# Decode attention: keys of both batches first, then the values of both

### What does this kernel compute?

```python
# decode, for each of 8 samples with 4 new tokens, 8 query heads over 2 key/value heads
o_cmp, p_cmp = attend_shared(q, kc, vc, dist, mask, table)        # compressed keys of the past
idx, ok = select_blocks(jnp.sum(p_cmp, axis=2), q_pos, n_slc)     # 16 blocks of 64, by the sums of p_cmp
o_slc = slc_sample(q, k_slc, v_slc, idx, ok, q_pos, cache_k_slc, cache_v_slc, layer, page_table, table)
o_win, ... = win_sample(q, k_win, v_win, cache_k_win, cache_v_win, q_pos, past_len, table)
o = g_nsa[0] * o_cmp + g_nsa[1] * o_slc + g_nsa[2] * o_win
# each branch: p = exp(s - max(s)) / sum(...), o = p @ v
```

### Which lines change?

The order becomes: keys of batch 0, keys of batch 1, values of batch 0, values of batch 1, for the gathers, the window loads and TensorE. The tiles Ss, Sw, Sc and scs exist once per batch, two of them laid over parts of kT. The selected softmax of batch 0 is cut into steps: its bias and selection stand on VectorE ahead of batch 1's first scores, its maximum ahead of group 4 of batch 1, its exponentials on ScalarE behind group 5, its scaling ahead of group 7. The selected softmax of batch 1 stands behind the copies of batch 0's turned weights. To make room, the first 32 of the 40 tiles of turned weights are laid over kt, where the turned keys lie, so these copies wait for the last scores of both batches.

```diff
-        Ss = sb("Ss", [P, W])
-        Sw = sb("Sw", [P, WIN + NS])
-        Sc = sb("Sc", [P, 256])
-        wt = sb("wt", [P, NTL, P])
-        kt = e.qT[:, :, :].rearrange("p r t -> p (r t)")[:, 0:8 * 512].rearrange("p (s x) -> p s x", s=8)
+        NWK = 32
+        Ss = [sb(f"Ss{b}", [P, W]) for b in range(NBAT)]
+        Sw = [sb("Sw", [P, WIN + NS]), e.kT[:, 1, 256:256 + WIN + NS]]
+        Sc = [sb("Sc", [P, 256]), e.kT[:, 1, 0:256]]
+        wt_end = sb("wt_end", [P, NTL - NWK, P])
+        kt_flat = e.qT[:, :, :].rearrange("p r t -> p (r t)")[:, 0:8 * 512]
+        kt = kt_flat.rearrange("p (s x) -> p s x", s=8)
+        wt_front = kt_flat.rearrange("p (t x) -> p t x", x=P)
+        wt = lambda t: wt_front[:, t, :] if t < NWK else wt_end[:, t - NWK, :]
...
+            for n in range(M, 2 * M):
+                sp.wait_ge(keys_turned, n - M + 1)
+                window(n, kwin, window_keys_landed, e.cache_k_win)
             for n in range(M):
                 window(n, vwin, window_values_landed, e.cache_v_win)
             for n in range(M, 2 * M):
-                sp.wait_ge(keys_turned, n - M + 1)
-                window(n, kwin, window_keys_landed, e.cache_k_win)
...
-                b, kv, half, m = x // 16, x // 8 % 2, x // 4 % 2, x % 4
-                if kv:
-                    pool.wait_ge(keys_turned, KG * b + M * (4 * half + 4) + m + 1)
-                elif b:
-                    pool.wait_ge(values_read, 8 * (b - 1) + 4 * half + m + 1)
+                kv, b, half, m = x // 16, x // 8 % 2, x // 4 % 2, x % 4
+                if 8 <= x < 24:
+                    pool.wait_ge(keys_turned, KG * ((x - 8) // 8) + M * (4 * half + 4) + m + 1)
+                elif x >= 24:
+                    pool.wait_ge(values_read, 4 * half + m + 1)
...
-                        x = 16 * b + (y - 1) // 4 * 4 + m
+                        x = 8 * b + (y - 1) // 4 * 4 + m
...
+            for b in range(NBAT):
                 if b:
                     pe.wait_ge(outputs_kept, b)
-                pe.wait_ge(selection_step, 4 * b + 4)
+                pe.wait_ge(selection_step[1], 2)
...
-                            x = 16 * b + 8 + 4 * half + m
+                            x = 16 + 8 * b + 4 * half + m
...
+            def softmax(b, i, s):
+                act.wait_ge(maxima_done[b], i + 1)
+                act.activation(s, s, ACT.Exp, bias=st[:, b, i:i + 1], accum_out=st[:, b, 3 + i:4 + i]).then_inc(exps_done[b], 1)
+
+            def keep_turned(b):
+                for y in range(0, NG, 2):
+                    act.wait_ge(weights_turned, NG * b + y + 1)
+                    copy_turned(lambda d, s: act.activation(d, s, ACT.Copy), b, y).then_inc(turned_kept_act, 1)
...
+                    if b and y == 5:
+                        softmax(0, 2, Ss[0][:, :])
+            act.wait_ge(scores_done, 2 * GRP)
+            keep_turned(0)
+            softmax(1, 2, Ss[1][:, :])
+            act.wait_ge(values_done, 1)
+            keep_turned(1)
...
+            def tail_bias(b):
                 dve.wait_ge(scores_kept, GRP * (b + 1))
-                dve.wait_ge(selection_step, 4 * b + 3)
-
-                last = Ss[:, PAST // 2:PAST].rearrange("p (s c) -> p s c", c=P)[:, :, P - 8:P]
+                last = Ss[b][:, PAST // 2:PAST].rearrange("p (s c) -> p s c", c=P)[:, :, P - 8:P]
                 link(tt(last, last, e.btail[:, :].rearrange("p (c s) -> p s c", s=CHK), ALU.add))
-                for half in range(2):
-                    v = Ss[:, half * PAST // 2:(half + 1) * PAST // 2].rearrange("p (s j c) -> p s j c", s=CHK, c=4)
-                    k = scs[:, half * 32:half * 32 + 32].unsqueeze(1).unsqueeze(3).to_broadcast([P, CHK, 32, 4])
-                    ins = tt(v, v, k, ALU.add)
-                    link(ins)
-                dve.sem_inc(selection_step, 1)
-                top(2, Ss[:, :])
-                weights(b, 2, Ss[:, :])
+
+            def selected(b, half):
+                v = Ss[b][:, half * PAST // 2:(half + 1) * PAST // 2].rearrange("p (s j c) -> p s j c", s=CHK, c=4)
+                k = scs[b][:, half * 32:half * 32 + 32].unsqueeze(1).unsqueeze(3).to_broadcast([P, CHK, 32, 4])
+                link(tt(v, v, k, ALU.add))
...
+            for b in range(NBAT):
+                first_scores(b)
+                keep_keys(b, 0)
+                block_sums(b)
+                keep_keys(b, 1)
+                evac(b, 0)
+                window_bias(b)
+                keep_keys(b, 2)
+                evac(b, 1)
+                select(b)
+                keep_keys(b, 3)
+                evac(b, 2)
+                weights(b, 1, Sw[b][:, :])
+                for y in range(4, GRP):
+                    if b and y == 4:
+                        top(0, 2, Ss[0][:, :])
+                    if b and y == 7:
+                        weights(0, 2, Ss[0][:, :])
+                    keep_keys(b, y)
+                    evac(b, y - 1)
+                evac(b, GRP - 1)
+                if b == 0:
+                    tail_bias(0)
+                    selected(0, 0)
+                    selected(0, 1)
+            dve.wait_ge(scores_done, 2 * GRP)
+            keep_turned(0)
+            tail_bias(1)
+            selected(1, 0)
+            selected(1, 1)
+            top(1, 2, Ss[1][:, :])
+            weights(1, 2, Ss[1][:, :])
+            outputs(0)
+            keep_turned(1)
+            outputs(1)
```

More of the change, by code:

```diff
@@ L1789, in stage_decode @@
         sc = sb("sc", [P, NBK + 1])
-        scs = sb("scs", [P, NBK + 1])
+        scs = [sb(f"scs{b}", [P, NBK + 1]) for b in range(NBAT)]
         m8 = sb("m8", [P, 8])
-        st = sb("st", [P, 8])
+        st = sb("st", [P, NBAT, 8])
         ring_landed = [sem(f"ring_landed{i}") for i in range(NR)]
@@ L1795, in stage_decode @@
         window_values_landed = [sem(f"window_values_landed{i}") for i in range(M)]
-        first_scores_done, first_scores_kept, blocks_summed, selection_step, keys_turned, keys_kept_act, keys_kept_dve, scores_done, scores_kept, maxima_done, exps_done, weights_scaled, weights_turned, turned_kept_act, turned_kept_dve, values_read, window_values_read, values_done, outputs_kept = (
-            sem(n) for n in ("first_scores_done", "first_scores_kept", "blocks_summed", "selection_step", "keys_turned", "keys_kept_act", "keys_kept_dve", "scores_done",
-                             "scores_kept", "maxima_done", "exps_done", "weights_scaled", "weights_turned", "turned_kept_act", "turned_kept_dve", "values_read", "window_values_read", "values_done", "outputs_kept"))
+        (first_scores_done, first_scores_kept, blocks_summed, keys_turned, keys_kept_act, keys_kept_dve, scores_done, scores_kept, weights_turned,
+         turned_kept_act, turned_kept_dve, values_read, window_values_read, values_done, outputs_kept) = (sem(n) for n in (
+            "first_scores_done", "first_scores_kept", "blocks_summed", "keys_turned", "keys_kept_act", "keys_kept_dve", "scores_done", "scores_kept",
+            "weights_turned", "turned_kept_act", "turned_kept_dve", "values_read", "window_values_read", "values_done", "outputs_kept"))
+        selection_step, maxima_done, exps_done, weights_scaled = ([sem(f"{n}{b}") for b in range(NBAT)] for n in (
+            "selection_step", "maxima_done", "exps_done", "weights_scaled"))
         rows_kept, rows_turned = sem("rows_kept"), sem("rows_turned")
@@ L1815, in _ @@
                 window(n, kwin, window_keys_landed, e.cache_k_win)
-            for n in range(M):
-                window(n, vwin, window_values_landed, e.cache_v_win)
             for n in range(M, 2 * M):
@@ L1820, in _ @@
                 window(n, kwin, window_keys_landed, e.cache_k_win)
+            for n in range(M):
+                window(n, vwin, window_values_landed, e.cache_v_win)
             for n in range(M, 2 * M):
@@ L1876, in turn @@
                     if t < TWIN:
-                        pe.wait_ge(weights_scaled, 3 * b + 1)
-                        src = Sc[:, t * P:(t + 1) * P]
+                        pe.wait_ge(weights_scaled[b], 1)
+                        src = Sc[b][:, t * P:(t + 1) * P]
                     elif t < TSLC:
-                        pe.wait_ge(weights_scaled, 3 * b + 2)
+                        pe.wait_ge(weights_scaled[b], 2)
                         a = (t - TWIN) * P
-                        src = Sw[:, a:min(a + P, WIN + NS)]
+                        src = Sw[b][:, a:min(a + P, WIN + NS)]
                     else:
-                        pe.wait_ge(weights_scaled, 3 * b + 3)
+                        pe.wait_ge(weights_scaled[b], 3)
                         a = (t - TSLC) * P
-                        src = Ss[:, a:min(a + P, W)]
+                        src = Ss[b][:, a:min(a + P, W)]
                     mm = pe.transpose(bank[y % 4][0:src.shape[1], (t % 4) * P:(t % 4 + 1) * P], src, e.ident)
@@ L1907, in _ @@
                         pe.wait_ge(blocks_summed, b + 1)
```

(79 more changed lines are left out.)

### What did one profiled run look like?

How to read it: one execution, slowest core, us unless ns; L and a number is a source line. 1 busy time by engine, 2 the same in 40 slices (tenths; PEclk the granted TensorE clock), 3 DMA queues, 4 the chain that set the end, 5 groups by cost and what they waited for, 6 DMA issues and landing times. The chain is left out here.

```text
span 2382.0 us, 32849 instructions
## 1 busy us (share of the span) xinstructions
PE 2141.6 (90%) x13512; PEld 1807.2 (76%) x13512; DVE 867.7 (36%) x1680; ACT 712.9 (30%) x1485; POOL 531.8 (22%) x506
## 2 busy tenths in 40 slices
PE   6694969987998899976679999999999999999998
PEld 4453635545554567754479999999999999999997
DVE  1647001104442677735541111545313413412424
ACT  2420300002331577743342223333202312311313
POOL 0280000011111566431212222212222221221220
PEclk8876779998999799987889999999999999999999
DMA  8102152315441332235731111311111111111121
GB/s 328 16 1 50 65 116 40 116 37 202 167 177 28 88 85 64 59 134 224 296 120 51 45 45 45 110 43 43 47 45 45 45 45 45 45 45 45 45 62 73
DMA packets 212868, 201.48 MB, mean 85 GB/s; under 512 B 37326, under 2 KB 194998, under 8 KB 204064
## 3 DMA queue, kind: packets, MB, share of 16 engines
q1 hardware_dynamic: 200926, 131.40, 18.9%
q0 software_dynamic: 9216, 67.11, 7.4%
q10 hardware_dynamic: 2578, 0.88, 0.2%
HBM read 177.62 MB, written 21.58 MB: 84 GB/s over the span
## 5 line engine op out<-in xcount | busy, mean ns | idle before, releaser
L2122 PE MATMUL ps<-tail,tail 128*128 128x356 f32 (+2 forms) x2304 | 755.9, 328 | 9.6 <-POOL tail L2520 9.6
L2124 PE MATMUL ps<-tail,tail 128*128 128x356 f32 (+2 forms) x2304 | 750.0, 326 | 0.0
L2123 PE MATMUL ps<-tail,tail 128*128 128x356 f32 (+2 forms) x2304 | 748.1, 325 | 0.0
L2122 PEld LDWEIGHTS ps<-tail,tail 128*128 128x128 f32 x2304 | 435.1, 189 | 12.3 <-POOL tail L2520 9.8
L2520 POOL TENSOR_TENSOR tail<-tail,tail 128x1024 fp32r<-128x1024 f32 x96 | 232.3, 2420 | 936.2 <-ACT tail L2367 936.2
L2123 PEld LDWEIGHTS ps<-tail,tail 128*128 128x128 f32 x2304 | 435.1, 189 | 2.5
L2124 PEld LDWEIGHTS ps<-tail,tail 128*128 128x128 f32 x2304 | 435.3, 189 | 0.0
L2367 ACT ACTIVATE tail<-tail 128x1024 fp32r<-128x1024 f32 x96 | 101.1, 1053 | 319.5 <-PE ps L2124 314.3
L2551 DVE SCALAR_TENSOR_TENSOR tail<-ps,mod,tail 128x346 f32<-128x346 f32 (+2 forms) x120 | 68.7, 573 | 344.3 <-PE ps L2124 335.0
L1625 POOL TENSOR_SCALAR pr<-pr,row_reciprocals,gT 128x640 f32<-128x640 f32 (+7 forms) x128 | 98.7, 781 | 115.8 <-DVE row_reciprocals L1744 114.2
L1259 PE MATMUL ps<-xT,w1T 128*128 128x512 f32 (+1 forms) x288 | 120.8, 576 | 0.0
(11 more groups left out here) (441 smaller groups left out, 2681.5 us busy)
## 6 DMA issues: line engine op xcount, KB each, us to landing
tail<-in_w_ff SPq DMA_DIRECT2D x64, 512.0 KB
wada_late<-in_w_ada SPq DMA_DIRECT2D x32, 512.0 KB, 4.0
wada<-in_w_ada SPq DMA_DIRECT2D x4, 2048.0 KB, 11.7
tail<-in_w_in SPq DMA_DIRECT2D x16, 512.0 KB
x_keep<-xT SPq DMA_DIRECT2D x1, 4224.0 KB
h_keep<-hT SPq DMA_DIRECT2D x1, 4224.0 KB
tail<-x_keep SPq DMA_DIRECT2D x1, 4224.0 KB, 13.0
xrow<-in_x_prompt SPq DMA_DIRECT2D x8, 512.0 KB, 6.7
```

What stands on the lines that cost most here:

```text
L2122: pe.matmul(out, whi[:, kw, :], xlo(kx), start=(i == 0), stop=False)
L2123: pe.matmul(out, wlo[:, kw, :], xhi(kx), start=False, stop=False)
L2124: mm = pe.matmul(out, whi[:, kw, :], xhi(kx), start=False, stop=(i == n - 1))
```

### How fast was the old version?

| what | value |
|---|---|
| measured time, median of three | 2383.9 us (2379.55 to 2388.23) |
| the profiled execution | 2383.85 us, span 2382.0 us |
| granted TensorE clock, mean | 0.932 |
| busy: TensorE, VectorE, ScalarE | 2141.6, 867.7, 712.9 us |
| transfers near decode, GB/s in slices of 59.55 us from 1012 us | 134, 224, 296, 120 |
| gathers of the whole program (queue q0) | 67.11 MB, 7.4% of 16 engines' span |

### Faster or slower?

Change in run time: -0.94%.

The changed kernel takes 2358.9 us (2357.0 to 2364.5), against 2384.1 us for the kernel before: a ratio of 0.9906, with an interval of 0.9889 to 0.9922, or 25 us. The profiled execution took 2359.43 us, with a span of 2357.6 us and a mean granted clock of 0.936.

The account below looks back on a forecast made before the run. It took decode's end as bound by a serial softmax hand-over leaving TensorE 15 to 17 us without work per batch; gains of 4 to 5, 11 to 16 and about 2 were summed as 16 to 20, giving 2367 us, range 2356 to 2377.

Parts of the forecast that it names:

- batch 0's softmax: Decode, batch 0's softmax under batch 1's keys: about 12.5 of 17 us stay as stalls, a gain of 4 to 5.
- the start of batch 1's keys: Decode, where batch 1's keys begin: about 2 us less.
- The bias and selection: Batch 0's softmax on VectorE, ahead of batch 1's first scores: 5.1 us that stall nearly all their length.
- 4.45 us maximum: Batch 0's softmax on VectorE, under batch 1's keys: costs some 3 us of stall.
- ScalarE's exponentials: Batch 0's softmax on ScalarE, under batch 1's keys: cost 3 us of stall.
- VectorE's scaling: Batch 0's softmax on VectorE, under batch 1's keys: costs 1.5 us of stall.
- Batch 1's softmax: Decode: 16 us of softmax lie beside 15 us of batch 0's value products, a gain of 11 to 16 us.
- the transfers: Batch 1's value gathers, 8.4 MB: 28 us at 296 GB/s, just in time for batch 1's turned weights.
- The rival: Batch 1's value gathers run at 134 GB/s, take 63 us, TensorE idles, kernel near 2400 us; chance of slower 0.05.

### Why was the prediction right, and where it was too small?

**The main cause.** The kernel became faster by 25.2 us (2384.1 to 2358.9), of which 23.5 lie in decode. Two thirds come from the overlap: before, TensorE stood nearly idle for 17.3 us in each batch while the selected softmax ran, and after the change the softmax of batch 0 runs under the keys of batch 1, and that of batch 1 under the value products of batch 0. With both softmaxes put back behind those stages and only the new order kept, decode took 149.2 us, against 133.8 with the change: 15.4 us are the overlap. The other 8.1 us, from 157.3 to 149.2, come from the new order itself. The times of the whole kernel divide much alike: 2376.4 us with the order alone, which is 17.4 above the change.

**The sum.** The prediction gave 4 to 5 us for batch 0's softmax, 11 to 16 for batch 1's and about 2 for the start of batch 1's keys, and wrote 16 to 20 us as their sum. These terms add up to 17 to 23. Its 2367 us is a gain of 17, the low end of that. The measured terms are about 5, 10 and 8 us. The first was about met, the second was forecast too large and the third far too small. That the measured 23.5 us lie so near the upper end is in part luck.

**Batch 0's softmax: right in its size, not in its parts.** The prediction gave a gain of 4 to 5 us, as about 12.5 of 17 us would return as stalls of batch 1's keys. With this part alone put back behind the keys, decode took 6.4 us more, or 5.3 without the first keys, which no edit touched; laid over the order alone, this part gave 4.7 (149.2 to 144.5). The stalls returned 11.5 us. They were not divided as forecast. The bias and selection held up the first group of keys by 6.4 us (from the last scores of batch 0 to the first scores of batch 1 it took 12.2 us in place of 5.8), where the forecast had 5.1, and the 4.45 us maximum cost 5.2 (a group every 8.1 us in place of 2.9), where the forecast had 3. ScalarE's exponentials and VectorE's scaling, forecast at 3 and 1.5 us, left waits of 0.3 us each. So two terms were 3.5 us too small and two were 3.9 too large: that they cancel is luck. The two large stalls are longer than the waits in them (4.91 and 3.39 us), as the clock fell too: the granted clock was 0.86 and 0.79 in these stretches, and the 12 turns behind the first wait took 2.49 us, where the same 12 take 1.53 in a later group. The forecast had no term for that. ScalarE's timeline with the change shows why its part was cheap: the exponentials lie behind the copies of their group, and four copies follow without a pause.

```profile
1128.81 3.73 ACT L1971 ACTIVATE Ss<-Ss,st 128x4128 f32<-128x4128 f32 x1
...
1132.53 2.05 ACT L1985 ACTIVATE qT<-ps 128x512 f32<-128x512 f32 x4
```

**Batch 1's softmax: right in kind, somewhat too large.** The forecast was 11 to 16 us. Made to wait for the products, this softmax cost 10.7 us of decode; laid over the order alone it gave 9.0 (149.2 to 140.2). Three things took the difference. Batch 0's output copies stand behind this softmax on VectorE, so TensorE waits 3.3 us at that place. Batch 0's products took 13.0 us with the softmax beside them and 11.5 without, for a reason that no run isolates. And batch 1's products grew from 9.4 to 12.3 us, since the gathers of their own values are still under way: without these gathers they took 9.4.

**The order: the step that failed.** The prediction took the transfers as neutral ("should hold") and counted only about 2 us for the start of batch 1's keys. Batch 1's values did come in time, but what gathers cost the products beside which they run was not in the sum. With the order alone, batch 1's keys took 3.0 us less, and batch 0's value products took 9.8 us in place of 15.4. Before the change, the gathers of batch 1's keys set out while batch 0's products ran. In the last 10.0 us of those products the transfer engines were 89% busy and the granted clock was 0.83, with gaps between products that no wait explains. The first fence has the two parts of that stage, and the second the longest of its gaps:

```profile
1127.62:1133.00 5.38, 5.25 (x172) 4.58 (x176) 0.00 (x0) 0.00 (x0) 0.00 (x0) 1.00 0.39 110
1133.00:1143.00 10.00, 7.82 (x158) 5.67 (x148) 0.00 (x0) 0.00 (x0) 4.04 (x5) 0.83 0.89 316
```

```profile
1139.38 0.37 PE L1919 MATMUL ps<-ring,wt 128*32 128x128 f32 x1 [0.99 <-issue]
```

With only these gathers left out of the kernel before, its products took 10.9 us and batch 1's keys 28.6 in place of 31.1. So these gathers, run beside these two stages, are the cause of 7.0 of the 8.6 us (5.6 and 3.0) that the stages give. In the keys, which also need what the gathers bring, the traffic and the wait for the data were not told apart. With 8.1 us in place of about 2 for the order, and a sum written too low, the time lay 8 us under the forecast of 2367, though within 2356 to 2377.

**The rival.** It had batch 1's gathered values arriving at 134 GB/s, so that TensorE would idle for them. The first of these gathers was issued at 1153.7 us and the last wait for one ended at 1178.35, which is 8.4 MB in 24.7 us, or 340 GB/s, and that wait was 0.90 us.

**The clock.** Before, TensorE turned the 33 tiles of Ss after 9.5 us of idling, in 5.84 us, with a granted clock of 0.69 over that stretch, so partly at 1.2 GHz. For batch 0 after the change it comes from the keys without a pause, the clock is 1.00 (2.4 GHz), and the same turns take 3.77 us: 2.1 us for which the forecast had no term. Batch 1's turns still follow a wait, and take 5.43. The page "TensorE: Matmul & The Clock Gate" of the Trainium skill (Part 1: The HAM clock gate) says that the throttled clock is the default and activity releases it; the trace agrees, with 5.84 us after idling and 3.77 after work.

### What carries over to other kernels?

A softmax between two phases of products can be cut into pieces and laid under the other batch's phase. But a long piece on the engine that also empties TensorE's banks can cost its full length and a little more, if TensorE can't run ahead of it: here a 4.45 us maximum cost 5.2 us, while 3.7 us of exponentials behind a group's copies cost 0.3. When the order of phases changes, look at which products the large gathers now run beside, and add that to the sum: here it was a third of the gain. A run with the overlap taken out and the order kept tells the two apart.

### What did the runs show of the hardware?

Value products of 320 small instructions took 9.4 us in every profile in which the transfer engines were quiet (2% busy), and 9.8 to 15.4 us with gathers or window loads under way, without waiting for their data except for 0.90 us in batch 1's products after the change. After the change the lost time shows as gaps without a releaser ("issue"), up to 1.90 us; before it, such gaps make 2.1 of the 6.0 us that batch 0's products lost, and the rest is products that ran slower, in part at the lower clock. How busy the transfer engines are doesn't decide it alone: with the order alone batch 0's products ran beside engines 61% busy, without such a gap, in 9.8 us.

A likely cause of the gaps, not isolated by any run, is the loading of TensorE's instructions through the same transfer engines. In the value products of the changed kernel and of the kernels made from it and from the one before, eight gaps of over 1 us have no releaser, and each ends 1.3 to 1.5 us after a 16 KB packet of the instruction queue has landed; in batch 1's products after the change, one lands at 1174.65 us and the next product starts at 1176.15. The four shorter gaps of the kernel before (0.30 to 0.99 us) don't follow this pattern. The instruction queue is active in quiet stages too. By queue, the packets, MB and share of 16 engines, in batch 1's products after the change:

```profile
q0 software_dynamic: 383, 2.74, 53.0%
q8 instruction: 3, 0.05, 1.4%
```

and in batch 1's products before it, where no gathers ran beside the instruction packets:

```profile
q8 instruction: 3, 0.05, 2.0%
```

The page "Runtime: NRT & Kernel Launch" of the Trainium skill (Instruction fetch mechanics) says that a sequencer fetches its instructions in blocks of 16 KiB through a DMA queue of its own, and that the cost of crossing from one block to the next is mostly hidden. The trace agrees where the path is quiet (three such packets in products of 9.4 us); beside gathers at 53% of the engines' time the same number of packets goes with 12.3 us (0.90 of it a wait for data), so there it may not be hidden.
